# Issuing the attention's per-sequence bias rows from ScalarE's hardware DMA queue instead of GpSimd's queue

## The diff under test

The rows of the first sequence are fetched by GpSimd as before, with a semaphore of their own. Those of the other seven are issued by ScalarE, in its hardware queue, right after the exponents of the sequence before; GpSimd's loop keeps the values only.

```diff
+        def fetch_bias(eng, b, s, done):
+
+            rows = bias_d.rearrange("(s i b) n -> s b i n", s=2, i=4)[s, b]
+            eng.dma_start(key_bias[s][0:P:GAP, :], rows.unsqueeze(1).to_broadcast([4, DT, PAST]))\
+               .then_inc(sem(f"{done}{s}"), 16)
...
@@ GpSimd @@
-            def fetch_bias(b, s):
-
-                rows = bias_d.rearrange("(s i b) n -> s b i n", s=2, i=4)[s, ds(b, 1)].rearrange("o i n -> (o i) n")
-                pool.dma_start(key_bias[s][0:P:GAP, :], rows.unsqueeze(1).to_broadcast([4, DT, PAST]))\
-                    .then_inc(sem(f"bias_fetched{s}"), 16)
-
...
             for s in range(2):
-                fetch_bias(0, s)
+                fetch_bias(pool, 0, s, "bias_first")
             for s in range(2):
                 fetch_values(0, s)
             with pool.Fori(1, DB) as b:
-                for s in range(2):
-                    pool.wait_ge(sem("sc_ready"), b * 2 + (s - 1))
-                    fetch_bias(b, s)
                 for s in range(2):
                     pool.wait_ge(fo_full, b * 2 + (s - 1))
                     fetch_values(b, s)
...
@@ ScalarE, loop over the sequences @@
                 exponents(2 * b + 1)
                 if b == DB - 1:
                     load_modulation(4, 1, "m")
+                else:
+                    for s in range(2):
+                        act.wait_ge(sem("sc_ready"), 2 * b + s + 1)
+                        fetch_bias(act, b + 1, s, "bias_fetched")
                 probs_turned(2 * b)
...
@@ VectorE, old_scores(g) @@
-                dve.wait_ge(sem(f"bias_fetched{s}"), 16 * (b + 1))
+                if b == 0:
+                    dve.wait_ge(sem(f"bias_first{s}"), 16)
+                else:
+                    dve.wait_ge(sem(f"bias_fetched{s}"), 16 * b)
```

## What the kernel has to compute

```python
def _fox_context(k_new, v_new, logf_new, past):
    ...
    k_past, v_past, logf_past = past
    lf = logf_past.astype(jnp.float32)
    suffix = lax.cumsum(lf, axis=1, reverse=True) - lf
    ...
    return k_all, v_all, f_new, jnp.concatenate([-suffix, f_new], axis=1), k_past.shape[1]

def _forgetting_attention(q, k, v, fq, fk, q_off):
    ...
        s = jnp.einsum('bqhd,bkhd->bhqk', q[:, a:b], k[:, :nk], preferred_element_type=jnp.float32) * scale
        s = s + jnp.swapaxes(fq[:, a:b], 1, 2)[..., None] - jnp.swapaxes(fk[:, :nk], 1, 2)[:, :, None, :]
        mask = jnp.arange(nk)[None, :] <= (q_off + jnp.arange(a, b))[:, None]
        p = jax.nn.softmax(jnp.where(mask, s, -jnp.inf), axis=-1)
        outs.append(jnp.einsum('bhqk,bkhd->bqhd', p.astype(v.dtype), v[:, :nk], preferred_element_type=jnp.float32))
```

## The kernel as it stood

| What | Value |
| --- | --- |
| time, median of 3 runs | 2018.23 us (2013.33 to 2018.85) |
| the profiled execution: its time, its span | 2015.44 us, 2013.8 us |
| TensorE's matmuls busy | 1615.1 us (80% of the span) |
| VectorE, ScalarE, GpSimd busy | 32%, 14%, 17% |
| moved by DMA | 674.03 MB, mean 335 GB/s |
| SyncE's hardware queue (q1) | 570.19 MB, 70.4% of 16 engines |
| ScalarE's hardware queue (q10) | 55.96 MB, 8.1% of 16 engines |
| GpSimd's software queue (q0) | 46.27 MB, 6.3% of 16 engines |

### Its profile

The page is one execution under the profiler, slowest core; times in us unless marked ns, Lnnn a source line. Parts: engine busy times, 40 slices in busy tenths (PEclk is TensorE's granted clock), DMA queues, the critical chain, the costliest instruction groups (busy, mean ns, idle before and its releaser), DMA issues. The chain is left out here.

```text
span 2013.8 us, 32299 instructions
## 1 busy us (share of the span) xinstructions
PE 1615.1 (80%) x12497; PEld 983.2 (49%) x12498; DVE 642.4 (32%) x1736; ACT 278.1 (14%) x609; POOL 332.3 (17%) x408
## 2 busy tenths in 40 slices
PE   6997988597788888777699877785887889987766
PEld 4455654354445554343356655543444555543433
DVE  0211235611413332222431244428212233321126
ACT  0221201111001111010012122211011111110100
POOL 3000100122212222221000100000222222222210
PEclk8998989699999999998899888897899999999997
DMA  9469883799999999996754399974899999999966
GB/s 350 176 262 351 311 324 100 294 419 423 423 387 402 394 421 419 393 400 267 259 190 179 109 383 380 374 280 193 316 425 423 409 421 401 422 419 403 411 254 223
DMA packets 113445, 674.03 MB, mean 335 GB/s; under 512 B 26263, under 2 KB 38679, under 8 KB 72884
## 3 DMA queue, kind: packets, MB, share of 16 engines
q1 hardware_dynamic: 66448, 570.19, 70.4%
q10 hardware_dynamic: 21108, 55.96, 8.1%
q0 software_dynamic: 25776, 46.27, 6.3%
HBM read 651.03 MB, written 46.94 MB: 347 GB/s over the span
## 5 line engine op out<-in xcount | busy, mean ns | idle before, releaser
L2375 PE MATMUL bank<-ring,work 128*64 128x256 f32 x4128 | 485.5, 388 | 109.2 <-DMA ring<-in_exp_w 106.7
L2375 PEld LDWEIGHTS bank<-ring,work 128*64 128x64 f32 x4128 | 327.5, 140 | 304.4 <-issue 123.9
L2387 PE MATMUL bank<-ring,work 128*64 128x512 f32 x1032 | 251.7, 605 | 63.8 <-DVE work L1812 59.9
L841 POOL DMA_INDIRECT work<-u_d,work x128 | 129.4, 1011 | 772.8 <-DVE work L1780 426.5
L1780 DVE COPY work<-work 128x1 int32<-128x1 int32 (+1 forms) x128 | 19.2, 153 | 657.7 <-ACT work L1231 656.9
L2103 PE MATMUL bank<-ring,uT 128*128 128x512 f32 (+1 forms) x768 | 218.8, 501 | 7.6 <-DVE u L1529 4.4
L2103 PEld LDWEIGHTS bank<-ring,uT 128*128 128x128 f32 (+1 forms) x768 | 104.1, 168 | 115.9 <-issue 98.4
L848 POOL DMA_INDIRECT pair_d<-work x128 | 133.1, 1040 | 114.6 <-issue 75.9
L2387 PEld LDWEIGHTS bank<-ring,work 128*64 128x64 f32 x1032 | 74.0, 136 | 151.7 <-issue 146.6
L1225 ACT COPY work<-bank 128x512 f32<-128x512 f32 x128 | 75.0, 586 | 368.8 <-PE bank L2387 368.7
L2367 PE MATMUL bank<-ident,work 128*128 128x128 f32 x516 | 97.5, 312 | 15.2 <-DMA work<-u_d,work 15.2
(11 more groups left out here) (366 smaller groups left out, 1554.0 us busy)
## 6 DMA issues: line engine op xcount, KB each, us to landing
ring<-in_exp_w SPq DMA_DIRECT2D x128, 2048.0 KB, 21.3
ring<-in_exp_w SPq DMA_DIRECT2D x128, 1024.0 KB, 20.8
ring<-in_ada_w SPq DMA_DIRECT2D x24, 2048.0 KB, 10.7
ring<-in_cache_k SPq DMA_DIRECT2D x64, 512.0 KB, 13.1
ring<-in_cache_v SPq DMA_DIRECT2D x64, 512.0 KB, 14.0
ring<-in_gla_w_in SPq DMA_DIRECT2D x6, 2048.0 KB, 17.3
ring<-in_kv_w_mod SPq DMA_DIRECT2D x4, 2048.0 KB, 11.1
work<-pair_d ACTq DMA_DIRECT2D x4, 2048.0 KB, 10.4
```

Source lines behind the costliest of these rows:

```text
L841: pool.indirect_dma_start(out=xg[:, s, :], out_offset=None, in_=u_d, in_offset=bass.IndirectOffsetOnAxis(ap=xi[:, s:s + 1], axis=0), bound ...
L2375: ins = mm(psum[s][64 * c:64 * c + 64, 0:2 * P].rearrange("p (a n) -> p a n", a=2), xT[:, s, j * P + 64 * half:j * P + 64 * half + 64], gu ...
L2387: ins = mm(psum[3 + s][64 * c:64 * c + 64, :], hT[:, s, 64 * f:64 * f + 64], w[:, f, c * 512:(c + 1) * 512], start=(f == 0), stop=(f == 1) ...
```

## Forecast, written ahead of the run

The prediction took the DMA engines to bound the attention loop (share 1.03 at 383 GB/s). Arrival 0, ScalarE's time 0 and engines' time -1 us gave 2018.2 - 1 = 2017.2 us, no change, range 2009 to 2023.

## Measured

New time over old: 1.0059, so slower.

| | before | after |
| --- | --- | --- |
| time, median of 8 runs each | 2017.97 us (2010.80 to 2021.16) | 2028.49 us (2022.41 to 2033.80) |
| ratio | | 1.0059, 95% interval 1.0041 to 1.0077 |
| profiled execution, time and span | 2015.44 us, 2013.8 us | 2027.93 us, 2026.2 us |

A forecast was written before the change was run, and what follows sets the result against it.

The forecast's parts named there:

- the third term: DMA engines' time in the attention loop: software queue 8.4 us against 5.4 at 383 GB/s; at most 3 back, 1 counted.
- The first term: Bias rows' arrival in the attention loop: about 1205.1 instead of 1207.2, before a wait TensorE's key scores end; worth 0.
- The second term: ScalarE's own time in the attention loop: the two issues go into its 1.48 us idle before TensorE's transposes; counted 0.
- The route to a slower end: Bias rows, sharing hardware queues with cache pages, land 3.9 us behind VectorE's start: 27 us, 2045 us; slower had chance 0.15.

## Afterwards

### Why the prediction was wrong

The prediction said no change, 2017.2 us, in a range of 2009 to 2023. Measured were 2028.49 us, slower by 0.59%.

**The cause.** In ScalarE's hardware queue a bias fetch runs on only 4 of the 16 DMA engines, because its source has 4 outer pieces (4 rows, each repeated 8 times). Two fetches a sequence, 262 KB, fall on few engines that also carry the cache pages, and a page is complete only when its last share is. So pages come late: a key page lands 16.5 us after its issue, not 13.4, and TensorE's weight loads wait for pages 60 times, not 10.

With the same bytes in the same queue, from a source whose copies lie in DRAM as one stretch of 32 rows, each fetch ended with 16 completion writes and the kernel took 2014.0 us; with the copies as 4 stretches it ended with 4 writes and took 2033.4; as 2 stretches, with 2 writes, 2041.9. The attention's loop lasted 187.7, 198.1 and 215.4 us in these three, 197.7 with the change and 190.1 before. Queue, issuer, bytes and moment were equal in the three. The place of the copies in DRAM changed with the number of pieces, but 2 stretches, nearer to one in this, cost more than 4.

The late shares can be counted. Each page raises its semaphore 16 times as it lands, and the trace has the time of each increment. For the 114 pages issued in the loop, the median time from issue to the increment, in us:

| bias fetches | 12th | 13th | 14th | 15th | 16th |
| --- | --- | --- | --- | --- | --- |
| before, GpSimd's queue | 12.3 | 12.3 | 12.5 | 12.9 | 13.8 |
| with the change, 4 outer pieces | 8.0 | 15.7 | 16.2 | 17.0 | 17.2 |
| 4 stretches | 8.8 | 14.8 | 15.6 | 16.3 | 17.3 |
| 2 stretches | 5.6 | 5.9 | 6.3 | 13.9 | 14.8 |
| 1 stretch of 32 rows | 9.1 | 9.4 | 9.7 | 9.8 | 10.1 |

As many of a page's 16 shares lag, by some 7 us, as the bias fetches have outer pieces: the last 4, the last 2, none.

The Trainium skill states this in "DMA: Bandwidth & Descriptors", section "Why a DMA increments its semaphore by 16 and not by 1": a DMA uses the largest number of engines, at most 16, that divides the outermost size of both its sides, and in a hardware queue each engine used posts one completion. The traces agree, with 16, 4 and 2 completion writes for 32, 4 and 2 outer pieces. The same section of the Trainium skill says that the hardware queue takes the lowest-numbered engines every time, while the software queue moves on to others. The records fit this: a sequence's two fetches kept 7 to 8 packets under way in GpSimd's queue and never more than 4 in ScalarE's, and with ScalarE's it is the last 4 shares of a page that lag (a step of over 3 us between the 12th and the 13th in 85% of the pages, in none before). Which engines these were, by number, no run shows.

**The step that failed is the third term, the DMA engines' time.** It set the time that the software queue took for 2.07 MB, 8.4 us of 16 engines, against 5.4 us at 383 GB/s, and concluded that at most 3 us could come back and nothing could be lost. (0.23 MB of this were the sequences' values, which stay in GpSimd's queue.) That spreads the bytes over all 16 engines. On 4 engines the excess of a loaded engine over an even share is 262 KB x (1/4 - 1/16) = 49 KB a sequence, 2.0 us at 383/16 = 24 GB/s, 14 us in seven sequences, as an estimated bound where all of it is waited for; between 4 stretches and one the loop measured 10.4 us. The pages came at the pace of the busiest engines, not of the sum: their last four shares at 15.7 to 17.2 us, the other twelve by 8.0.

**The first term, that the rows arrive before they are needed, was right in its conclusion, wrong in its basis.** The bias rows were not waited for: VectorE's first use still followed TensorE's key scores, after 5.13 us of idle time in the sequence shown. But the 5.1 us to landing came from a load of 256 KB, which proved no model for 32 rows from 4 pieces. By the increments of their semaphores the rows of the two groups landed 8.6 and 10.8 us after their issue (medians), against 8.3 and 9.4 in the software queue. Those of the second group were there only 0.4 to 1.3 us before VectorE took them. A sequence's bias packets took 6.4 to 7.1 us from the first to the last, longer than the 4.8 to 6.0 us in the software queue.

**The second term held: the two issues cost ScalarE nothing.** It issued them at 1205.73 and 1206.30, and its next copy at 1208.91 still waited 1.94 us for TensorE. The issue came 3.8 us after VectorE's last half of scores for the first group began, where GpSimd's came after 3.9: no later at all, since ScalarE issues while its exponent is still running.

**The route to a slower end was another.** The prediction's way to a slower end was that VectorE waits for late bias rows, priced at 2045 us. With 4 engines no wait for a bias row shows. With 2 engines such waits do appear, 34 us in total on VectorE, and there the time was 2041.9 us, at a granted clock of 0.77 around the loop instead of 0.90.

**What stays open.** The loop's 7.6 us come from one profile of each kernel; the 10.5 us of the medians hold 3 us more. Of the 7.6 us, 3.5 lie between VectorE's first use of bias rows in the first and in the eighth sequence (166.8 us, 163.3 before) and 4.1 behind it (35.8 us, 31.7 before), where the last six value pages landed 18.4 to 24.4 us after their issue, 11.1 to 18.4 before. In that pair the loop also began 5.5 us later. With the kernel before, to which only unused copies were added, it began 11.0 us later in an execution 7.7 us longer, while the medians differ by 2 us, so that start scatters without the change. Likewise the medians of 4 stretches and of one differ by 19 us, their loops by 10.4; the profile of one stretch is that of its fastest execution, 2006.47 us. What the difference outside the loop is made of wasn't tried. TensorE's clock does not explain the longer loop: it was 0.90 around the loop with the change, 0.87 before and 0.85 with one stretch.

### What to carry to other kernels

Before a small transfer is moved to a hardware queue, look at the outermost size of its source and of its destination: the profile's packet counts tell on how many engines it ran, since in the hardware queue a fetch ended here with one small packet for each of its engines. Where the DMA engines are the limit, price a transfer by the time on its busiest engine, because the big loads beside it wait for that one. A broadcast of few rows is the trap: here 4 rows, each repeated, made 4 outer pieces. The same rows laid out in DRAM as one stretch brought the time to 0.9982 of the kernel before, copying included (0.9965 to 0.9998, a gain barely clear of none).

### What the runs showed of the hardware

- A fetch of 128 KB into 32 partitions took 36 packets in ScalarE's hardware queue with 4 outer pieces in its source, 48 with 32 and 34 with 2; in GpSimd's software queue it took 144, of which 112 were small.
- With two such fetches a sequence on 4 engines, 0.26 MB beside 8.4 MB of pages, key pages landed 16.5 us after their issue; with the fetches spread over 16 engines, 10.0 us; with GpSimd's fetches, 13.4 us. The loop is 2.4 us shorter with 16 engines than with GpSimd's fetches, by one profile of each, so those may have cost something as well.
- With fetches of 4 outer pieces the last 4 of a page's 16 semaphore increments came some 7 us behind the others, with 2 outer pieces the last 2; with 32, or from GpSimd's queue, no such gap showed.
- The mean DMA share and rate of the sequence's stretch shown did not tell of the unevenness: 1.03 and 383 GB/s before, 1.03 and 381 after. Around the whole loop they fell, from 1.00 and 365 GB/s to 0.97 and 351, and the landing times of the pages showed it plainly.
